# A third query-weight chunk kept on chip, paid for with one place of the expert-row ring

## The chip, the cores and the metric

The kernel runs on one core of one Trainium2 chip. The time is the device time of one execution in microseconds (us). The kernel before takes 3092.07 us, the median of three runs (3091.64 to 3093.28).

## The reference

One decoder layer in float32 over 1024 tokens of width 1024: a mixer (sliding-window attention in one half of the heads, gated DeltaNet in the other, one input and one output projection), a LayerNorm, and then PEER, a retrieval over 16384 single-neuron experts, with a second LayerNorm. What matters here is PEER, cut to its core:

```
q = (xb @ w_query).reshape(L, 8, 2, 128)
s = einsum('lhpd,hpkd->lhpk', q, sub_keys)
vals, idx = top_k(s, 16)
... candidates of the two halves, the 16 best of each head ...
u = expert_u[expert]; v = expert_v[expert]
h = gelu(einsum('ld,lhkd->lhk', xb, u))
out = einsum('lhk,lhkd->ld', h * gate, v)
```

Each token reads 8 x 16 = 128 experts, and each expert is a row of `u` and a row of `v`, 4 KB each. For all tokens that is 1.07 GB out of the memory of the chip, and no two tokens share a read.

## The kernel before, in words

**Blocks and rows.** The tokens are cut into eight blocks of 128, one token in each partition (the experts of a pair are laid out so that two rows together serve the block). A block needs 128 gathers, numbered j = 0 to 127 here and called rows. One gather is an indirect DMA that GpSimd issues (L541): it reads one u-v pair of 8 KB for each of the 128 partitions, 1.05 MB in all, and puts it into a place of `ring`. The ring has RING = 10 places of 8 KB in each partition; row j of block n goes to place (n x 128 + j) mod RING.

**What happens to a row.** VectorE waits for its landing and takes the dot product of its u half with the token (L1849, the function `experts` of VectorE). When both rows of a pair are done, ScalarE applies gelu and the gate and writes a small diagonal matrix for each row (L1329, L1332, L1336). PE then multiplies the diagonals by the v halves into the sums `expert_sum` (L1007); the last matmul of a row increments `added`. GpSimd, before it issues row j, waits for `added` to reach row j - RING (L536), and, at j = 0, 32, 64 and 96, for the expert numbers (`staged`, written on VectorE by `by_pair`, L1829). GpSimd does nothing else. `added` starts at RING, so the first ten rows wait for no other row.

**The order of the work.** All engines run the same list of marks (`EARLIER`, `NEXT_IN`, `AFTER_IN`, class `Marks`). At each mark the engine does one or two pairs of rows. The marks of the mixer of block n and of its queries take the pairs of block n - 1 (49 of 64 pairs); after the expert numbers of block n's first two heads are known, block n - 1 is closed (`turn_over`), and the other 15 marks, in which the input projection of the coming blocks is done, take the first pairs of block n itself. So in time a block's rows run: first the pass over the input weights, with much of VectorE's own work (top-k of the remaining heads); then attention, delta rule, output projection and LayerNorm of the next block; then its queries and the top-k of the first heads, which release the next block's gathers. The last block has no next block: after its own marks only its rows are left.

**The weights.** All weights are cut into 23 chunks of 1.05 MB (8 KB in each partition): chunks 0 to 10 are the input projection, 11 to 14 the output projection, 15 to 22 the queries of PEER (two heads' lists in two chunks). Two of them, 17 and 20 (`KEPT`), stay in `kept` after their first load. The others are loaded again for every block (the input chunks for every second block, which then serve two), in halves of 0.52 MB, into the two `chunk` tiles, which so hold four halves. The list of loads is `LOADS`; SyncE issues load g as soon as the half that lay in its place is used up (L498 to L500: it waits for `half_used` of load g - 4). PE waits for a half's arrival just ahead of its first matmul (`half_there`). In the queries a chunk is 32 matmuls of 128 columns (L614).

**The first block.** Before the first gather the ring is empty, so SyncE uses it for the first weights: there are EARLY = 2 + RING places, the two `chunk` tiles and the ring's places, and chunk number s of `STREAMED` goes to place s mod EARLY, after the chunk that lay there is used (L487 to L489). The kept chunks go straight into `kept` with no wait. At the first ten gathers GpSimd waits until the last chunk in that place is used (L549). The first output chunk, 11, is first read by matmuls set into the delta rule's gaps (`spare`).

The lines that the change touches:

```
RING = 10
KEPT = (IN_CHUNKS + OUT_CHUNKS + 2, IN_CHUNKS + OUT_CHUNKS + 5)
STREAMED = [c for c in range(CHUNKS) if c not in KEPT]
EARLY = 2 + RING * 2 * D // (KT * W)
...
ring = sb("ring", RING * 2 * D)
kept = sb("kept", len(KEPT) * KT * W)
...
pool.wait_ge(*added.at(n, j - RING + 1))
gather(n, j)
```

Of the kernel before, what the change touches and what calls it, by code (L numbers as in the profile page):

```python
# [46 lines left out]
IN_CHUNKS = (HEADS * HD + 2 * KV * HD + 4 * DH * DK) // W  # L47
OUT_CHUNKS = D // W
Q_CHUNKS = LISTS * P // W
CHUNKS = IN_CHUNKS + OUT_CHUNKS + Q_CHUNKS  # L50
RING = 10
PAIRS = SLOTS // 2
SPAN = P // 2
PART = SLOTS // 4
DIAGS = 4
KEPT = (IN_CHUNKS + OUT_CHUNKS + 2, IN_CHUNKS + OUT_CHUNKS + 5)
STREAMED = [c for c in range(CHUNKS) if c not in KEPT]
EARLY = 2 + RING * 2 * D // (KT * W)

# [6 lines left out]
def in_pass(n):  # L66

    two = [m for m in (n + 1, n + 2) if m < NB]
    kinds = [(kind, two, PASS_BANKS[t]) for t, kind in enumerate(FLAT_KINDS if n % 2 else CONV_KINDS)] if two else []
    if n == 0:  # L70
        kinds += [(kind, [1], (b,)) for kind, b in zip(FLAT_KINDS, (5, 3, 4))]
    return kinds
# [7 lines left out]
def _use(c, blocks, streamed, halves=(0, 1)):  # L80
    for half in halves:
        if streamed:
            LOADS.append((c, blocks[-1], half))
    for m in blocks:
        for half in halves:
            HALF_USED[c, m, half] = len(HALF_USED) + 1
            if streamed:
                LOAD_OF[c, m, half] = len(LOADS) - len(halves) + halves.index(half)
# [6 lines left out]
for _n in range(NB):  # L95
# [4 lines left out]
    for _c in range(IN_CHUNKS + OUT_CHUNKS, CHUNKS):  # L100
        _use(_c, [_n], _n > 0 and _c not in KEPT)
    for _kind, _blocks, _ in in_pass(_n):
# [90 lines left out]
def build(nc, io):  # L193
    ctx = ExitStack()
    with ctx:
        def sb(name, cols, dt=F32, parts=P):
            return ctx.enter_context(nc.sbuf_tensor(name, [parts, cols], dt))

        def sem(name):
            return ctx.enter_context(nc.semaphore(name))  # L200

        def signal(name, per_block=1, before=0):
            return Signal(sem(name), per_block, before)
# [27 lines left out]
        chunk = [sb(f"chunk{i}", KT * W) for i in range(2)]  # L231
        ring = sb("ring", RING * 2 * D)
        kept = sb("kept", len(KEPT) * KT * W)

# [48 lines left out]
        late_in = sem("late_in")  # L283
        kept_in = [sem(f"kept_in{i}") for i in range(len(KEPT))]
        early_in = [sem(f"early_in{i}") for i in range(EARLY)]
# [86 lines left out]
        late_gates = signal("late_gates", 1)  # L372
        gathered = [sem(f"gathered{i}") for i in range(RING)]
        dotted = signal("dotted", SLOTS)
# [3 lines left out]
        diag_ready = signal("diag_ready", SLOTS)  # L378
        added = signal("added", SLOTS, before=RING)
        sums_read = signal("sums_read", 1, before=1)  # L380
# [18 lines left out]
        def place(n, j):  # L399

            r = (n * SLOTS + j) % RING
            return ring[:, r * 2 * D:(r + 1) * 2 * D]

        def arrived(n, j):

            return gathered[(n * SLOTS + j) % RING], 16 * ((n * SLOTS + j) // RING + 1)

# [34 lines left out]
        def kept_chunk(c):  # L442
            i = KEPT.index(c)
            return kept[:, i * KT * W:(i + 1) * KT * W]
# [29 lines left out]
        def _(sp):  # L474
# [5 lines left out]
            for c in range(1, CHUNKS):  # L480
                if c == IN_CHUNKS:
                    sp.dma_start(x1[:, :], io["x"][0]).then_inc(x_loaded.sem, 16)
                if c in KEPT:
                    sp.dma_start(kept_chunk(c), io["weights"][c]).then_inc(kept_in[KEPT.index(c)], 16)
# [1469 lines left out]
```

## Time and profile before

| | |
|---|---|
| median of three runs | 3092.07 us |
| the profiled execution | 3092.87 us |
| its span (first to last instruction) | 3091.0 us |
| bytes that the DMA engines moved | 1235.90 MB, mean 400 GB/s |
| of these, the gathers' queue | 1073.81 MB, 84.0% of the 16 engines' span |
| and the queue of the weights and inputs | 154.32 MB, 12.7% |
| mean granted clock of TensorE | 0.88 of full speed |

The profile is of one execution. The span is the time from its first to its last instruction; the execution's own time is 1.9 us more. Busy times are per engine; the DMA share is the mean over the core's 16 DMA engines, and can stand a little above 1 in a short window. Times of rows are microseconds from the start of the span. "Idle before" is an engine's idle time ahead of an instruction, with what released it.

### The profile page before, as it was taken

What the parts mean: (1) busy time and instruction counts of PE and PEld (TensorE: products, weight loads), DVE (VectorE), ACT (ScalarE), POOL (GpSimd) and SP (SyncE); (2) the same over time, 40 slices, a digit from 0 to 9 for tenths busy, and PEclk for the clock granted to TensorE, in tenths of its full rate; (3) what the DMA queues carried; (4) which work ended last, traced back from release to release, by engine and by line L of the source; (5) the groups of instructions that cost most, each with busy time, mean ns of one, the idle gap of its engine ahead of it and who ended that gap; (6) DMA issues with size and microseconds to landing.
All of it is one profiled execution on the core that took longest, in us unless ns stands there. A gap on an engine that the chain in (4) does not pass through costs nothing.

```text
span 3091.0 us, 37872 instructions
## 1 busy us (share of the span) xinstructions
PE 2352.3 (76%) x11842; PEld 1330.6 (43%) x11842; DVE 2239.9 (72%) x5638; ACT 1121.6 (36%) x3530; POOL 1195.2 (39%) x1028
## 2 busy tenths in 40 slices
PE   8996878868788677877779778886778767785654
PEld 7773435424356343544346343542435434351111
DVE  5488656986679766897658966699657986678645
ACT  4123533254333533235322353224432363323222
POOL 0034452344423454234533345234443344434442
PEclk9998999989899898988989889988988889887777
DMA  8199999999999999999999999999999999999997
GB/s 350 42 383 412 420 421 406 412 413 420 420 408 418 417 420 420 397 407 419 420 419 404 416 420 421 407 399 413 420 420 404 418 418 420 420 372 421 410 421 323
DMA packets 189000, 1235.90 MB, mean 400 GB/s; under 512 B 21752, under 2 KB 21880, under 8 KB 54656
## 3 DMA queue, kind: packets, MB, share of 16 engines
q0 software_dynamic: 147456, 1073.81, 84.0%
q1 hardware_dynamic: 39168, 154.32, 12.7%
q10 hardware_dynamic: 2176, 5.36, 0.4%
q8 instruction: 95, 1.56, 0.2%
q14 instruction: 105, 0.86, 0.1%
HBM read 1229.21 MB, written 4.19 MB: 399 GB/s over the span
## 4 chain that ended last, share of the span: by engine, by line
DVE 32%; PE 29%; DMA 25%; ACT 6%; issue 5%; POOL 2%; DVEq 0%; POOLq 0%; SPq 0%; ACTq 0%
DMA ring<-in_uv,expert_used 24%; DVE ring L1849 14%; PE expert_sum L1007 13%; PE bank L614 7%; PE bank L621 2%; PE bank L603 2%; ACT diag L1336 2%; POOL ring L541 2%; DVE arena L1477 2%; DMA chunk<-in_weights 1%; DVE conv L1497 1%; DVE arena L1792 1%; DVE arena L1789 1%; DVE arena L1492 1%; DVE arena L1486 1%
## 5 line engine op out<-in xcount | busy, mean ns | idle before, releaser
L541 POOL DMA_INDIRECT ring<-in_uv,expert_used x1024 | 1195.0, 1167 | 1863.2 <-PE expert_sum L1007 1413.1
L1007 PE MATMUL expert_sum<-ring,diag 128*64 128x512 f32 x4096 | 1185.8, 708 | 639.1 <-ACT diag L1336 638.1
L1849 DVE CUSTOM_DVE_ANT_0 ring<-ring,x_pair 128x1024 f32<-128x1024 f32 x1024 | 1227.6, 1223 | 478.6 <-DMA ring<-in_uv,expert_used 472.8
L1007 PEld LDWEIGHTS expert_sum<-ring,diag 128*64 128x64 f32 x4096 | 312.3, 155 | 1261.0 <-issue 1246.4
L1329 ACT ACTIVATE h_raw<-h_raw 128x2 f32<-128x2 f32 x512 | 104.1, 203 | 1457.5 <-DVE h_raw L1849 1456.4
L1336 ACT ACTIVATE diag<-const,h_raw 128x64 f32<-128x64 f32 x1024 | 292.6, 332 | 4.9 <-PE expert_sum L1007 4.9
L1332 ACT ACTIVATE h_raw<-h_raw,gate_used 128x1 f32<-128x1 f32 x1024 | 245.6, 286 | 16.8
L614 PEld LDWEIGHTS bank<-oT,chunk 128*128 128x128 f32 x1344 | 152.7, 192 | 22.7 <-issue 22.7
L614 PE MATMUL bank<-oT,chunk 128*128 128x128 f32 x1344 | 158.6, 277 | 0.0
L1477 DVE MAX8 arena<-arena 128x8 f32<-128x128 f32 (+1 forms) x384 | 103.7, 325 | 32.6 <-ACT arena L1282 27.3
L603 PE MATMUL bank<-chunk,oT 128*128 128x256 f32 x464 | 110.0, 388 | 0.0
L603 PEld LDWEIGHTS bank<-chunk,oT 128*128 128x128 f32 x464 | 85.7, 191 | 41.1 <-issue 30.7
L614 PEld LDWEIGHTS bank<-o_cat,chunk 128*128 128x128 f32 x768 | 92.2, 200 | 21.2 <-issue 20.7
L621 PEld LDWEIGHTS bank<-arena 128*128 128x128 f32 x640 | 80.7, 202 | 41.4 <-issue 37.9
L614 PE MATMUL bank<-o_cat,chunk 128*128 128x128 f32 x768 | 96.8, 286 | 0.1
L1329 ACT ACT_TABLE_LOAD x74 | 94.9, 1283 | 5.2 <-DVE h_raw L1849 3.9
L621 PE MATMUL bank<-arena 128*128 128x128 f32 x640 | 90.5, 294 | 2.0 <-ACT arena L1236 0.6
L1849 DVE DVE_READ_ACCUMULATOR2_ANT h_raw<- 128x1 f32 x1024 | 83.9, 82 | 0.0
L1278 ACT COPY arena<-bank 128x512 f32<-128x512 f32 x32 | 18.7, 585 | 176.7 <-PE bank L614 176.7
L595 PE MATMUL bank<-chunk,o_cat 128*128 128x256 f32 x320 | 76.9, 392 | 7.2 <-DMA chunk<-in_weights 7.0
L1497 DVE SCALAR_TENSOR_TENSOR conv<-conv_in,conv_w,conv 128x128 f32<-128x128 f32 x288 | 77.8, 344 | 0.0
L614 PEld LDWEIGHTS bank<-xT_even,chunk 128*128 128x128 f32 x576 | 67.4, 196 | 13.7 <-issue 13.7
(276 smaller groups left out, 2621.6 us busy)
## 6 DMA issues: line engine op xcount, KB each, us to landing
chunk<-in_weights SPq DMA_DIRECT2D x228, 512.0 KB, 8.2
ring<-in_weights SPq DMA_DIRECT2D x17, 1024.0 KB, 23.9
ring<-in_uv,expert_used POOLq DMA_INDIRECT x1024, 15.5
chunk<-in_weights SPq DMA_DIRECT2D x4, 1024.0 KB, 20.4
x<-in_x SPq DMA_DIRECT2D x8, 512.0 KB, 14.6
out<-oT ACTq DMA_DIRECT2D x8, 512.0 KB, 9.2
o_cat<-in_xT SPq DMA_DIRECT2D x7, 512.0 KB, 14.6
xT_even<-in_xT SPq DMA_DIRECT2D x4, 512.0 KB, 10.0
```

The source lines that it names most:

```text
L541: pool.indirect_dma_start(out=place(n, j), out_offset=None, in_=io["uv"], in_offset=bass.IndirectOffsetOnAxis(ap=expert_used[:, j:j + 1], ...
L595: mm = pe.matmul(out, act[:, k, :], w[:, k % 4, :], start=(k == 0), stop=(k == KT - 1))
L603: mm = pe.matmul(out, act[:, k, :], w[:, k % 4, :], start=(k == ks[0]), stop=(k == ks[-1]))
L614: mm = pe.matmul(out, w[:, k % 4, i * P:(i + 1) * P], act[:, k, :], start=(k == 0), stop=(k == KT - 1))
L621: mm = pe.matmul(out[:, hs], lhsT[:, hs], rhs[:, hs], start=True, stop=True)
L1007: mm = pe.matmul(expert_sum[i][c * SPAN:(c + 1) * SPAN, :], diag[:, (j % DIAGS) * SPAN:(j % DIAGS + 1) * SPAN], place(n, j)[:, D + i * 512 ...
L1329: act.activation(h_raw[:, pair[0]:pair[1] + 1], h_raw[:, pair[0]:pair[1] + 1], ACT.Gelu).then_inc(gelued.sem, 1)
L1332: act.activation(h_raw[:, j:j + 1], h_raw[:, j:j + 1], ACT.Copy, scale=gate_used[:, j:j + 1]).then_inc(weighted.sem, 1)
L1336: act.activation(diag[:, (j % DIAGS) * SPAN:(j % DIAGS + 1) * SPAN], C["halves"], ACT.Copy, scale=h_raw[:, j:j + 1]).then_inc(diag_ready.s ...
L1477: ins = dve.max(values[:, one[part]], one[2])
L1497: stt(out=convo[:, t, :], in0=conv3[n % 2][:, t, k:k + P], scalar=conv_w[:, t * TAPS + k:t * TAPS + k + 1], in1=convo[:, t, :], op0=ALU.mu ...
L1849: dve.tensor_tensor_reduce(u, u, x_pair[:, (j % 2) * D:(j % 2 + 1) * D], 1.0, 0.0, ALU.mult, ALU.add, h_raw[:, j:j + 1]).then_inc(dotted.s ...
```

## The change

One more chunk is kept: chunk 15, the first of the query chunks, joins 17 and 20, so `kept` grows by 8 KB in each partition. The ring loses one place, also 8 KB in each partition. All else follows from the two constants: `STREAMED` has 20 chunks, EARLY is 11, `LOADS` has no entry for chunk 15, row j waits for row j - 9, and `added` starts at 9.

```
-RING = 10
+RING = 9
 PAIRS = SLOTS // 2
 SPAN = P // 2
 PART = SLOTS // 4
 DIAGS = 4
-KEPT = (IN_CHUNKS + OUT_CHUNKS + 2, IN_CHUNKS + OUT_CHUNKS + 5)
+KEPT = (IN_CHUNKS + OUT_CHUNKS, IN_CHUNKS + OUT_CHUNKS + 2, IN_CHUNKS + OUT_CHUNKS + 5)
 STREAMED = [c for c in range(CHUNKS) if c not in KEPT]
 EARLY = 2 + RING * 2 * D // (KT * W)
```

## Rows read from the trace of the kernel before

**Rows 1.** The page: busy us and share of each engine; 40 slices of the span.

```profile
PE 2352.3 (76%) x11842; PEld 1330.6 (43%) x11842; DVE 2239.9 (72%) x5638; ACT 1121.6 (36%) x3530; POOL 1195.2 (39%) x1028
...
DMA  8199999999999999999999999999999999999997
GB/s 350 42 383 412 420 421 406 412 413 420 420 408 418 417 420 420 397 407 419 420 419 404 416 420 421 407 399 413 420 420 404 418 418 420 420 372 421 410 421 323
```

**Rows 2.** The page: the chain that ended last, by engine and by line.

```profile
DVE 32%; PE 29%; DMA 25%; ACT 6%; issue 5%; POOL 2%; DVEq 0%; POOLq 0%; SPq 0%; ACTq 0%
DMA ring<-in_uv,expert_used 24%; DVE ring L1849 14%; PE expert_sum L1007 13%; PE bank L614 7%; PE bank L621 2%; PE bank L603 2%; ACT diag L1336 2%; POOL ring L541 2%; DVE arena L1477 2%; DMA chunk<-in_weights 1%; DVE conv L1497 1%; DVE arena L1792 1%; DVE arena L1789 1%; DVE arena L1492 1%; DVE arena L1486 1%
```

**Rows 3.** The page: DMA issues, KB each, median us from issue to landing.

```profile
chunk<-in_weights SPq DMA_DIRECT2D x228, 512.0 KB, 8.2
...
ring<-in_uv,expert_used POOLq DMA_INDIRECT x1024, 15.5
```

**Rows 4.** Windows of block 1: PE, PEld, DVE, ACT, POOL busy; clock; DMA; GB/s.

```profile
537.00:665.00 128.00, 92.10 (x390) 51.27 (x390) 120.49 (x366) 41.48 (x136) 50.37 (x46) 0.87 1.00 406
665.00:765.00 100.00, 80.81 (x388) 43.15 (x386) 68.05 (x134) 53.98 (x155) 45.10 (x39) 0.88 1.01 421
```

**Rows 5.** The waits of the whole span: us in total, times, longest.

```profile
POOL ring L541 <- PE expert_sum L1007: 1413.1, 413, 21.4
...
DVE ring L1849 <- DMA ring<-in_uv,expert_used: 472.8, 380, 3.5
```

**Rows 6.** Timeline of VectorE at row 125 of block 0.

```profile
529.69 1.23 DVE L1849 CUSTOM_DVE_ANT_0 ring<-ring,x_pair 128x1024 f32<-128x1024 f32 x1 [3.50 <-DMA ring<-in_uv,expert_used]
...
535.91 0.73 DVE L1829 CAST expert_used<-arena 64x16 uint32<-64x16 f32 x4
```

**Rows 7.** Row 0 of the last block: its issue, and that gather's time to landing.

```profile
2746.54 1.16 POOL L541 DMA_INDIRECT ring<-in_uv,expert_used  x1 [18.82 <-DVE expert_used L1829]
...
DMA to landing us min/median/max: 5.9/5.9/5.9
```

**Rows 8.** Timeline of GpSimd in block 1: rows 19 to 22, then 37 and 38.

```profile
588.51 0.94 POOL L541 DMA_INDIRECT ring<-in_uv,expert_used  x1 [0.30 <-issue]
594.45 0.94 POOL L541 DMA_INDIRECT ring<-in_uv,expert_used  x1 [5.00 <-PE expert_sum L1007]
595.68 0.94 POOL L541 DMA_INDIRECT ring<-in_uv,expert_used  x1 [0.30 <-issue]
601.75 1.07 POOL L541 DMA_INDIRECT ring<-in_uv,expert_used  x1 [5.13 <-PE expert_sum L1007]
...
637.43 1.95 POOL L541 DMA_INDIRECT ring<-in_uv,expert_used  x1 [0.30 <-issue]
649.96 0.94 POOL L541 DMA_INDIRECT ring<-in_uv,expert_used  x1 [10.58 <-PE expert_sum L1007]
```

**Rows 9.** Time to landing of the gathers issued at 588.51, 595.68 and 637.43.

```profile
DMA to landing us min/median/max: 10.5/10.5/10.5
...
DMA to landing us min/median/max: 11.0/11.0/11.0
...
DMA to landing us min/median/max: 17.5/17.5/17.5
```

**Rows 10.** Timeline in block 0: gathers of rows 29, 30; VectorE at row 29.

```profile
249.96 0.93 POOL L541 DMA_INDIRECT ring<-in_uv,expert_used  x1 [0.30 <-issue]
263.37 1.97 POOL L541 DMA_INDIRECT ring<-in_uv,expert_used  x1 [12.47 <-PE expert_sum L1007]
...
263.30 1.22 DVE L1849 CUSTOM_DVE_ANT_0 ring<-ring,x_pair 128x1024 f32<-128x1024 f32 x1
...
266.76 0.25 DVE L1818 TENSOR_REDUCE small<-gate 128x6 f32<-128x96 f32 x1 [2.23 <-ACT gate L1286]
```

**Rows 11.** The last block: the chain's piece of row 67; gather of row 68.

```profile
2911.30 12.54 DMA ring<-in_uv,expert_used
...
2920.01 0.94 POOL L541 DMA_INDIRECT ring<-in_uv,expert_used  x1 [7.77 <-PE expert_sum L1007]
```

More of the change, by code:

```diff
@@ L50 @@
 CHUNKS = IN_CHUNKS + OUT_CHUNKS + Q_CHUNKS
-RING = 10
+RING = 9
 PAIRS = SLOTS // 2
@@ L55 @@
 DIAGS = 4
-KEPT = (IN_CHUNKS + OUT_CHUNKS + 2, IN_CHUNKS + OUT_CHUNKS + 5)
+KEPT = (IN_CHUNKS + OUT_CHUNKS, IN_CHUNKS + OUT_CHUNKS + 2, IN_CHUNKS + OUT_CHUNKS + 5)
 STREAMED = [c for c in range(CHUNKS) if c not in KEPT]
```

## The prediction

> **What bounds the kernel now.** I read the page first: no engine is busy for more than 76% of the span, but the DMA strip shows nine tenths or more in nearly every slice from the fifth on, at some 420 GB/s [rows 1]. The chain that ended last alternates between a gather in flight, a dot product on DVE, and the expert matmuls on PE; the largest single item is the gather, with 24% [rows 2]. The issues say what fills the queues: 1024 gathers of 1.05 MB and 228 half chunks of weights of 0.52 MB; a gather lands 15.5 us (median) after its issue [rows 3]. So gathers normally queue behind one another. The windows say at what rate: 421 GB/s in the middle of block 1, when nothing but gathers moves, and 406 in the stretch before it, where VectorE is busy for 120 of 128 us [rows 4]. The waits show both sides of the ring: GpSimd waits 413 times for PE to free a place, VectorE 380 times for a row to land [rows 5].
>
> So each block has two regimes. From the first gather of a block's rows to about row 75 VectorE and PE set the pace, landed rows lie waiting, and the ring is full. From there to the next block's first expert numbers the transfers set it. At the end of block 0's rows VectorE waits 3.50 us for row 125, reads it at 529.69, and the numbers that release block 1's gathers are written by 536.64, 7.0 us later [rows 6]. What shortens the transfers ahead of that row shortens the block; what leaves the DMA engines idle earlier in it lengthens it.
>
> **The weights: 7 MB fewer.** Chunk 15 is now loaded once, in both kernels during the first block; the loads for blocks 1 to 7 fall away, 14 of the 228 half loads [rows 3], 7 x 2 x 0.524 = 7.34 MB. At 421 GB/s [rows 4] that is 17.4 us, 2.5 us in each of seven blocks. It is on the path: the load stands between the output projection's chunks and the other query chunks, just ahead of the stretch in which VectorE waits for rows, and the last such wait alone, 3.50 us [rows 6], is longer than 2.5 us. Before the seven blocks' wait for row 125 I find 3.5 us in four and 2.5 us in three. Bounds: 0 if VectorE met another wait at once, 17.4 us; I take all of it, since row 125's wait is the nearest row. PE reads the chunk from another tile, same matmuls, same number: nothing. SP issues 14 DMAs fewer, and later loads only move forward.
>
> **The first block's loads.** One early place fewer means that chunk 11 waits for chunk 0 to be used, and chunk 15 no longer waits. As many bytes move, and the first matmul on chunk 11 comes long after, in the delta rule's gaps. Nothing; if it were late, it could cost no more than one chunk's transfer, 2.5 us.
>
> **The ring: nine places.** A gather for row j now waits for row j-9. PE frees places in pairs, so the even rows keep their event and each odd row takes the event of its successor: one pair later. This is free as long as the row still has others ahead of it in the queue. It costs where the engines run dry first. The price of a lone gather, from issue to landing, is 5.9 us [rows 7]. So the test for every odd row is: issue of the next row, plus 5.9, against its landing now.
> - Block 1, rows 19, 21 and 37 [rows 8, 9]: row 19 would be issued at 594.45 instead of 588.51 and land at 600.4, against 588.51 + 10.5 = 599.0: 1.4 late. Row 21: 601.75 + 5.9 = 607.7 against 595.68 + 11.0 = 606.7: 1.0. Row 37: 649.96 + 5.9 = 655.9 against 637.43 + 17.5 = 654.9: 1.0. Row 51 gives 0.7 in the same way. These do not add up: a queue that is late by 1.4 is later at row 37 only if VectorE has been held up between. It is held up around row 47, where the rows arrive just in time, so row 51 comes on top: 2.0 us.
> - The same subtraction over all rows gives at most 2.6 in block 3 and 2.4 in block 5 (rows 19 and 21), with row 37 and 51 small again: 3.0 and 2.9 us with the same reasoning. Blocks 2, 4 and 6 show nothing above 0.2: 0.3 together.
> - Block 0, row 29: issued at 249.96, its place would be free only at the next event, 263.37. It lands at 269.3, where VectorE reads it at 263.30 now. VectorE's next work begins at 266.76 [rows 10], so it starts at 270.5, 3.7 late; a queue that has lost one row is 2.5 late. I take 3.0.
> - The last block, row 67: 2920.01 + 5.9 = 2925.9 against 2911.30 + 12.54 = 2923.84 [rows 11]: 2.1. After that the rows land 16 to 18 us after issue, and a queue one row shorter still has others waiting.
> Sum of the ring: 2.0 + 3.0 + 2.9 + 0.3 + 3.0 + 2.1 = 13.3 us. Lower bound: zero, if the startup of a gather hides better than in rows 7. Upper bound: two whole rows for each of blocks 1 to 6 (one in the pass, one after VectorE has been held up), 2 x 2.5 x 6 = 30, plus 3.7 and 2.5: 36 us. I take the value of the subtraction, which is nearest to rows of this kernel.
>
> A rule weighed against this. The lone gather takes 5.9 us from its issue, of which GpSimd's part is 1.2 [rows 7]. The Trainium skill (DMA: Bandwidth & Descriptors, Anatomy of one DMA) fits a gpsimd-issued DMA with 2.0 us plus the bytes at 436 GB/s, which gives an estimate of 4.4 us here; by that block 1 would lose nothing, the ring would cost some 5 us in all, and the time would be 3080. The measured row decides.
>
> **Sum.** -17.4 + 13.3 = -4.1 us. The profiled execution took 3092.87 (span 3091.0), 0.8 above the median of 3092.07; the difference is taken off the median: 3088.0 us. GpSimd's own instructions, 0.94 us for most gathers [rows 8], stay unchanged, and no new wait stands ahead of another queue: GpSimd issues nothing but gathers, so behind its later wait there is only the next gather.
>
> **Rivals.**
> 1. The tenth place was spare: the queue never runs dry because of it, and all of the weights' share is kept: 3092.1 - 17.4 = 3074.7. For it speak the 421 GB/s [rows 4] and the median landing of 15.5 us [rows 3]; against it rows 19 and 21 of block 1, which land 10.5 and 11.0 us after issue [rows 9] and so have less in hand, and the 406 GB/s of that stretch [rows 4]. Chance 0.15.
> 2. One row per block: at each dry spell the queue has delivered one row fewer, and VectorE turns that into time once in each block: 6 x 2.5 + 3.7 + 2.5 = 21 us, against 17.4: 3095.9. For it speaks that VectorE reads rows as they land in the middle of every block; against it that in blocks 2, 4 and 6 the subtraction leaves nothing. Chance 0.23.
> 3. Slower. After a late row VectorE is late, PE frees its places later, and the next odd row (51, 63) meets an engine that has run dry again; so the block pays twice. It decides from the point where rows 37 and 51 are both late by more than what VectorE had in hand, 1 to 2 us. Price 36 us: 3092.1 - 17.4 + 36 = 3110.7. For it: GpSimd's wait ahead of row 38 is 10.58 us long [rows 8]; against it: the lateness at 37 and 51 is 1.0 and 0.7. Chance 0.17. The Trainium skill (Perfetto Trace Analysis, Optimization Strategy) says that the same gap repeated on the engine that should be saturated can mean too little SBUF for the next tile; by that the ring should not be the one to shrink, and the repeated wait of GpSimd is such a gap, but the DMA engines, which are the saturated ones, show it only in part.
> That the change does nothing is excluded: the loads are gone from the list by its own code.
>
> **How the numbers follow.** My forecast, the subtraction, has 0.45, with its own range of 3082 to 3094. About 0.2% or 6.2 us is what a measurement of this kernel can tell from no change, so the edges are 3085.9 and 3098.3. Faster: rival 1 whole, and somewhat under half of the forecast's own: 0.15 + 0.19 = 0.34. Slower: rival 3 whole, and a fifth of rival 2: 0.17 + 0.05 = 0.22. The rest, 0.44, is no change. The range leaves out about half of rival 1 and the upper half of rival 3: 3076 to 3106.
>
> **What would show it.** Right: 214 half loads in place of 228; row 125's wait on VectorE still there; GpSimd's waits for PE longer in sum, though its gathers land sooner, at a median near 14 us; the 40 us stretches around 600, 650 and 2920 a few GB/s lower; the periods of blocks 2, 4 and 6 shorter by about 2.5 us, those of 1, 3 and 5 unchanged within 1 us; block 0 longer by some 0.5 us and the tail by 2. Wrong: odd blocks shorter by 2.5 too (rival 1), all blocks unchanged (rival 2), or the stretch from row 37 to row 75 longer by over 2.5 us in every block (rival 3).

## The result, and the profile after

The kernel after takes 3114.04 us in the median of its runs (3109.1 to 3117.4), beside 3093.28 us for the kernel before on the same chip; the ratio is 1.0050, with a 95% interval of 1.0036 to 1.0065. By the ratio it is 15.5 us slower, where the sum said 4.1 faster; the two medians, of five runs each, lie 20.8 us apart. Its time is above the forecast's range (3076 to 3106). Below, a cost or a gain in us is the ratio to the kernel before, run beside it on the same chip, times 3093, unless two medians are named. The traced execution took 3114.31 us, its span is 3112.4.

The page of the kernel after: busy time; GB/s in 40 slices; the bytes; then the chain that ended last, by engine and by line.

```profile
PE 2366.8 (76%) x11842; PEld 1333.7 (43%) x11842; DVE 2241.0 (72%) x5638; ACT 1120.6 (36%) x3530; POOL 1182.2 (38%) x1028
...
GB/s 348 41 381 414 420 421 400 393 405 420 420 405 404 413 414 420 387 395 420 421 419 389 394 420 421 401 378 407 419 420 401 407 399 420 420 369 419 403 421 321
DMA packets 186984, 1228.56 MB, mean 395 GB/s; under 512 B 21528, under 2 KB 21656, under 8 KB 52640
...
PE 37%; DMA 26%; DVE 24%; ACT 6%; issue 6%; POOL 1%; ACTq 0%; DVEq 0%; POOLq 0%; SPq 0%
DMA ring<-in_uv,expert_used 24%; PE expert_sum L1007 16%; DVE ring L1849 10%; PE bank L614 10%; PE bank L595 2%; PE bank L603 2%; ACT diag L1336 2%; PE bank L621 2%; DMA chunk<-in_weights 1%; DVE conv L1497 1%; DVE arena L1477 1%; PE bank L967 1%; POOL ring L541 1%; ACT h_raw L1329 1%; DVE oT L1867 1%
```

The work is the same but for the 7.34 MB fewer that moved: the busy times of VectorE and ScalarE stand within 1.1 us of [rows 1], and PE runs the same 11842 matmuls, busy 14.5 us longer at a mean granted clock of 0.876 for 0.880. The mean clock does not explain the loss: the kernel with the ring alone, below, had 0.888 in its traced execution, and that took 3121.47 us. The slices that touched 420 still do; the low ones are lower (slices 7 and 8: 400 and 393, where [rows 1] have 406 and 412). In the chain, the gathers keep their 24%, but VectorE's share went from 32 to 24% and PE's from 29 to 37% [rows 2]: the two lines that grew are the expert sums (13 to 16%) and L614, the query and projection matmuls (7 to 10%).

The issues of after (KB each, median us to landing):

```profile
chunk<-in_weights SPq DMA_DIRECT2D x214, 512.0 KB, 9.3
ring<-in_uv,expert_used POOLq DMA_INDIRECT x1024, 13.4
```

Fourteen half loads are gone, as foreseen (214 for 228). Gathers land 2.1 us sooner after their issue than in [rows 3], which is the shorter queue and no gain.

Windows of block 1 in after (PE, PEld, DVE, ACT, POOL busy; clock; DMA; GB/s), cut 2 us earlier than [rows 4] because its first gather is issued at 535.1 in place of 537.5:

```profile
535.00:663.00 128.00, 98.62 (x408) 54.04 (x407) 115.73 (x358) 42.05 (x132) 48.30 (x44) 0.85 0.98 389
663.00:763.00 100.00, 74.39 (x372) 39.45 (x374) 70.86 (x139) 53.28 (x154) 48.42 (x40) 0.91 1.01 421
```

The pure-gather stretch is untouched at 421 GB/s. The pass fell from 406 to 389: 17 GB/s over 128 us is 2.2 MB, two rows that were not delivered.

The waits of after, over the whole span:

```profile
POOL ring L541 <- PE expert_sum L1007: 1437.3, 408, 15.1
...
DVE ring L1849 <- DMA ring<-in_uv,expert_used: 504.2, 419, 4.6
...
DVE oT L1867 <- PE expert_sum L1007: 49.5, 8, 8.0
```

VectorE waits 31 us longer for rows than in [rows 5]. The third line is the surprise. L1867 is where VectorE closes a block with the last expert sums, once per block. In the kernel before it waited there for 24.3 us in all, now for 49.5:

```profile
DVE oT L1867 <- PE expert_sum L1007: 24.3, 8, 3.4
```

In before each of these waits is 2.9 to 3.4 us, and no run has a shorter one: it is the time that the last pair takes through ScalarE and PE.

GpSimd in block 1 of after; the lines are the gathers of rows 19 to 22, then 37:

```profile
595.45 0.94 POOL L541 DMA_INDIRECT ring<-in_uv,expert_used  x1 [5.49 <-PE expert_sum L1007]
596.69 1.27 POOL L541 DMA_INDIRECT ring<-in_uv,expert_used  x1 [0.30 <-issue]
602.75 0.94 POOL L541 DMA_INDIRECT ring<-in_uv,expert_used  x1 [4.79 <-PE expert_sum L1007]
603.99 1.00 POOL L541 DMA_INDIRECT ring<-in_uv,expert_used  x1 [0.30 <-issue]
...
653.17 0.94 POOL L541 DMA_INDIRECT ring<-in_uv,expert_used  x1 [10.56 <-PE expert_sum L1007]
```

The landing of the gather issued at 602.75:

```profile
DMA to landing us min/median/max: 9.8/9.8/9.8
```

Row 19 now heads the pair and bears the wait that row 20 bore in [rows 8], which is what the prediction described. But row 21 lands at 612.5, 9.8 us after its issue and not 5.9: half chunks of the input weights, and row 20, are in flight with it. With nine places and no half chunks in the pass (a run below) the same row takes 5.9. Row 37 is the step at its expected price: issued at 653.17, it lands at 658.79, 5.6 us later.

The kernel before had shown this price already. Row 0 of a block has all but no gather ahead of it: the one before lands within 0.3 us of its issue, or sooner. In the last block, where no half chunk is loaded beside it, it took the 5.9 us of [rows 7]; in block 1 it took 7.9, and in the blocks 1 to 6 whose landing the trace has, 7.8 to 8.5, each beside one half load in flight:

```profile
537.54 1.17 POOL L541 DMA_INDIRECT ring<-in_uv,expert_used  x1 [21.24 <-PE expert_sum L1007]
...
DMA to landing us min/median/max: 7.9/7.9/7.9
```

### The profile page after: what moved, and what is told of

The parts are those of the page before. It is cut to its first block, busy times and chain, and to the rows that moved or that the text cites. A ratio compares the mean times of both kernels' runs of the same rounds, so it can differ in the third digit from the quotient of the medians.

```text
span 3112.4 us, 37837 instructions
## 1 busy us (share of the span) xinstructions
PE 2366.8 (76%) x11842; PEld 1333.7 (43%) x11842; DVE 2241.0 (72%) x5638; ACT 1120.6 (36%) x3530; POOL 1182.2 (38%) x1028
## 4 chain that ended last, share of the span: by engine, by line
PE 37%; DMA 26%; DVE 24%; ACT 6%; issue 6%; POOL 1%; ACTq 0%; DVEq 0%; POOLq 0%; SPq 0%
DMA ring<-in_uv,expert_used 24%; PE expert_sum L1007 16%; DVE ring L1849 10%; PE bank L614 10%; PE bank L595 2%; PE bank L603 2%; ACT diag L1336 2%; PE bank L621 2%; DMA chunk<-in_weights 1%; DVE conv L1497 1%; DVE arena L1477 1%; PE bank L967 1%; POOL ring L541 1%; ACT h_raw L1329 1%; DVE oT L1867 1%
## 5 line engine op out<-in xcount | busy, mean ns | idle before, releaser
L541 POOL DMA_INDIRECT ring<-in_uv,expert_used x1024 | 1182.0, 1154 | 1900.1 <-PE expert_sum L1007 1437.3
L1007 PE MATMUL expert_sum<-ring,diag 128*64 128x512 f32 x4096 | 1199.8, 715 | 646.5 <-ACT diag L1336 645.4
L614 PEld LDWEIGHTS bank<-oT,chunk 128*128 128x128 f32 x1120 | 127.2, 192 | 17.0 <-issue 17.0
L614 PE MATMUL bank<-oT,chunk 128*128 128x128 f32 x1120 | 131.8, 277 | 0.0
L614 PEld LDWEIGHTS bank<-o_cat,chunk 128*128 128x128 f32 x768 | 89.6, 195 | 20.5 <-issue 20.1
L614 PE MATMUL bank<-o_cat,chunk 128*128 128x128 f32 x768 | 94.1, 281 | 0.1
L614 PEld LDWEIGHTS bank<-oT,kept 128*128 128x128 f32 x768 | 87.6, 192 | 12.3 <-issue 11.4
L614 PE MATMUL bank<-oT,kept 128*128 128x128 f32 x768 | 91.2, 277 | 0.7 <-ACT oT L1273 0.7
## 6 DMA issues: line engine op xcount, KB each, us to landing
ring<-in_uv,expert_used POOLq DMA_INDIRECT x1024, 13.4
```

Of the source, the lines that this page charges most:

```text
L541: pool.indirect_dma_start(out=place(n, j), out_offset=None, in_=io["uv"], in_offset=bass.IndirectOffsetOnAxis(ap=expert_used[:, j:j + 1], ...
L614: mm = pe.matmul(out, w[:, k % 4, i * P:(i + 1) * P], act[:, k, :], start=(k == 0), stop=(k == KT - 1))
L1007: mm = pe.matmul(expert_sum[i][c * SPAN:(c + 1) * SPAN, :], diag[:, (j % DIAGS) * SPAN:(j % DIAGS + 1) * SPAN], place(n, j)[:, D + i * 512 ...
```

## The experiments

Four questions: what does the ring cost alone, what do the weights bring alone, do the two add up, and which engine takes back what the weights bring. In the expectations, theory S says that a gather asked for late pays more where half chunks of weights share the DMA engines; theory P says that, because PE frees places in pairs, nine places are worth no more than eight.

### The ring alone

```
-RING = 10
+RING = 9
```

> Only the ring is changed (nine places, two kept chunks as before). Theory A (the ring's term was far too small, about 30 us instead of 13, and the weights gave about 9 us instead of 17): 3093 + 30 = 3123 us. Theory B (the ring costs more still, 38 us, and the weights gave their whole 17.4): 3131. Theory C (the ring cost the forecast 13 and the loss is in how the kept chunk shifts the order of the half loads): 3106.

Measured: 3119.68 us, 1.0063 [1.0046, 1.0081] of before: 19.5 us, not 13.3, and between the sizes of theories A and C. The periods between first gathers of blocks 1 to 6 grew by 3.8, 2.8, 3.6, 3.0, 6.7 and 3.0 us, block 0 shrank by 0.3 and the tail grew by 4.3. That is one trace of each kernel, 28.7 us apart in their spans, so the pattern is read from it and not the size. Blocks 2, 4 and 6, for which the row-by-row test had left 0.3 us together, pay like the others.

```
-RING = 10
+RING = 8
```

> The ring has eight places, two kept chunks as before. Theory A (each place is one row of 2.5 us less in the queue at each dry spell, so the cost grows with every place): twice the cost of nine places or more, 3093 + 60 = 3153 us or above. Rival P (pairs: with nine places only the odd row of a pair is asked for later, but PE needs both rows, so nine places are worth no more than eight): about the time of nine places, within 5 us.

Measured: 3170.58 us, 1.0236 [1.0215, 1.0256]: 73 us. The ninth place is worth 53 us and the tenth 20. P is refuted: nine places are far from worth only eight. The cost was expected at 60 us or above. One row of 2.5 us per block does not cover the ninth place: in the traces, eight places lose 13 us against nine in block 0 and 1.7 to 6.5 in each of blocks 1 to 6, and no run tells why.

The next pair leaves out the half loads of the input pass in blocks 1 to 7, with ten places and with nine:

```
-                for kind, blocks, _ in in_pass(n):
-                    for c in KINDS[kind]:
-                        for half in range(2):
-                            load(LOAD_OF[c, blocks[0], half])
...
+                if c < IN_CHUNKS and m > 0:
+                    return kept_chunk(KEPT[0]).rearrange("p (k c) -> p k c", k=KT)[:, ks, :]
```

> Ten places, two kept chunks, but the input projection's chunks of blocks 1 to 7 are not loaded: the pass reads a kept query chunk in their place (the input projection of those blocks is computed with wrong weights). 88 half loads or 46 MB fewer, 110 us of transfers. Serves as the base of the next run. If the transfers set the time everywhere: 3095 - 110 = 2985 us; since VectorE sets the pass, rather half of that, 3040.

> As the run before, with nine places. Theory S (the ring's cost in the pass, 2 to 6 us in each block by row 27, comes from the half chunks that share the engines with a row asked for late): with no half chunks in the pass, rows 19 to 27 are at most 0.5 us later than with ten places, and the whole ring costs 10 us or less. Rival (the cost is the row alone, wherever it stands): 20 us as with the loads, 2 us or more at row 27 of each block.

Measured: 3070.03 us (0.9907 [0.9887, 0.9926]) with ten places and 3091.64 (0.9978 [0.9966, 0.9990]) with nine, a difference of 21.6 us between the medians. S is right about the place and wrong about the sum. This is how much later than with ten places VectorE's dot products start, counted from their block's first gather, worked out from the timelines:

```
                     block    1     2     3     4     5     6
all loads, at row 27         2.0   2.8   1.7   2.0   5.7   2.4
all loads, at row 47         4.5   4.1   4.8   4.1   6.0   3.1
all loads, next first gather 3.8   2.8   3.6   3.0   6.7   3.0
no pass loads, at row 27     0.9  -0.1  -1.7  -0.1   0.1  -0.6
no pass loads, at row 47     3.8   3.1   0.4   2.4   2.7   2.0
no pass loads, next gather   3.1   5.0  -0.7   2.8   3.2   2.6
```

Without half chunks beside them, rows 19 and 21 cost next to nothing (row 27 is on time, or up to 0.9 us late), much as theory S wants. Yet by row 47 some 2 to 4 us are lost in five of the six blocks (block 3 loses 0.4), and the total is the same. This fits the prediction's second rival, priced there at 21 us: one row is missing in the queue when VectorE catches up with it, wherever it was lost. The pass loads themselves were a miss as well: leaving out 46 MB, 109 us of transfer at 421 GB/s, gave 29 us (0.93%), where 55 were expected.

### The weights alone

Ten places; chunk 15 is not loaded but taken from where chunk 17 is kept. The matmuls are the same.

```
-KEPT = (IN_CHUNKS + OUT_CHUNKS + 2, IN_CHUNKS + OUT_CHUNKS + 5)
+KEPT = (IN_CHUNKS + OUT_CHUNKS, IN_CHUNKS + OUT_CHUNKS + 2, IN_CHUNKS + OUT_CHUNKS + 5)
+LOADED = (IN_CHUNKS + OUT_CHUNKS + 2, IN_CHUNKS + OUT_CHUNKS + 5)
+SLOT = {c: LOADED.index(c) if c in LOADED else 0 for i, c in enumerate(KEPT)}
```

> Only the load of chunk 15 is taken away, the ring keeps its ten places: chunk 15 is read from the place of kept chunk 17, so the first two heads' queries are computed with the wrong weights and the experts chosen from them are others. Theory A: about half of the weights' share arrives, 3093 - 9 = 3084 us. Theory B: all of it, 3076. Theory C: no gain or a loss, 3093 or more, with the query stretch or the pass longer than before.

Measured: 3084.14 us, 0.9954 [0.9936, 0.9972]: 14.2 us gained, where the prediction took 17.4. Its traced execution is the longest of its six (3091.65), so the place of the loss is read from it and not the size:

```profile
DVE oT L1871 <- PE expert_sum L1011: 44.7, 8, 8.4
```

That is L1867 of the other kernels. The wait at the close of a block is 44.7 us, against 24.3 in before and 26.1 with nine places alone. So it comes with the missing load and not with the ring.

### Which engine takes it back

The trace of after at the end of block 2's rows. PE runs from 1234.48 with a single gap of 0.68 us (piece by piece, the matmuls of the query chunks with a row's expert sums between them) up to its last pieces:

```profile
1234.48 3.84 PE L614 MATMUL bank<-oT,kept 128*128 128x128 f32 x32
...
1279.26 1.94 PE L1007 MATMUL expert_sum<-ring,diag 128*64 128x512 f32 x8
1281.12 1.16 PE L967 MATMUL bank<-sub_keys,arena 128*128 128x128 f32 x8
1282.60 1.94 PE L1007 MATMUL expert_sum<-ring,diag 128*64 128x512 f32 x8 [0.32 <-ACT diag L1336]
```

The same place in the kernel before:

```profile
1227.47 3.84 PE L614 MATMUL bank<-oT,chunk 128*128 128x128 f32 x32
...
1274.11 1.16 PE L967 MATMUL bank<-sub_keys,arena 128*128 128x128 f32 x8
1277.40 1.94 PE L1007 MATMUL expert_sum<-ring,diag 128*64 128x512 f32 x8 [2.13 <-ACT diag L1336]
```

VectorE at the same place, in after (the expert numbers, then the close of block 2, then row 0 of block 3):

```profile
1272.98 0.72 DVE L1829 CAST expert_used<-arena 64x16 uint32<-64x16 f32 x4
...
1284.68 2.78 DVE L1867 SCALAR_TENSOR_TENSOR oT<-x_pair,expert_sum 64x512 f32<-64x512 f32 x4 [8.05 <-PE expert_sum L1007]
...
1294.29 1.23 DVE L1849 CUSTOM_DVE_ANT_0 ring<-ring,x_pair 128x1024 f32<-128x1024 f32 x1
```

and in before:

```profile
1272.89 0.72 DVE L1829 CAST expert_used<-arena 64x16 uint32<-64x16 f32 x4
...
1279.49 2.78 DVE L1867 SCALAR_TENSOR_TENSOR oT<-x_pair,expert_sum 64x512 f32<-64x512 f32 x4 [2.94 <-PE expert_sum L1007]
...
1289.20 1.22 DVE L1849 CUSTOM_DVE_ANT_0 ring<-ring,x_pair 128x1024 f32<-128x1024 f32 x1
```

The numbers are ready at the same time in both, so the gathers start at the same time (1274.5 and 1274.6). But PE enters this stretch at 1234.48 in place of 1227.47 and ends 5.2 us later, VectorE waits 8.05 us for it in place of 2.94, and row 0 of block 3 is taken up 5.1 us later. The granted clock of the stretch is 1.00 in both.

Block 2 is one of the two in which PE had most in hand. In block 5 of the kernel before the same place reads:

```profile
2379.47 1.16 PE L967 MATMUL bank<-sub_keys,arena 128*128 128x128 f32 x8
2380.95 1.94 PE L1007 MATMUL expert_sum<-ring,diag 128*64 128x512 f32 x8 [0.32 <-ACT diag L1336]
```

Over the blocks, from PE's first query matmul to the close, and PE's idle time before its last expert sums:

```
                 block    0     1     2     3     4     5     6
before, us to the close  52.1  50.5  52.0  50.2  51.0  50.2  50.2
before, PE's last idle    2.26  0.63  2.13  0.32  1.11  0.32  0.32
after, us to the close   50.2  50.2  50.2  50.2  50.2  50.2  50.2
after, PE's last idle     0.32  0.32  0.32  0.32  0.32  0.32  0.32
```

The kernel with the weights part alone has 50.2 and 0.32 in every block too. So 50.2 us is what PE needs for the stretch, and once the load is gone PE alone sets it. What PE had in hand in before is what stood above 0.32: 0 to 1.9 us per block, 4.9 us in all seven. The missing load was to give 2.5 us per block.

If PE takes the gain back, it must return when PE has less to do in that stretch. So the next four kernels leave out three of every four matmuls of chunk 15 (of the four terms that each half adds to a sum only the last is computed), in before, in after, with the weights part alone and with the ring part alone:

```
+                        first = c == IN_CHUNKS + OUT_CHUNKS
+                        for k in ks[-1:] if first else ks:
```

> The kernel before, but 12 of the 16 matmuls on chunk 15 are left out in every block (the first two heads' queries are then sums over a quarter of the width, and the experts chosen are others): about 2.8 us less work for TensorE in the query stretch of each block, nothing else moved. Theory Q (before the change, that stretch is set by the transfers, VectorE waiting for rows): no change, within 6 us of 3095. Rival (TensorE sets it already): 7 x 2.8, about 20 us faster, 3075.

> The changed kernel with the same 12 of 16 matmuls on chunk 15 left out. Theory Q (with the chunk's load gone, TensorE is what ends the query stretch; VectorE runs ahead, and waits at the block's end for the last expert sums, which gives back part of the weights' gain): 15 to 20 us faster than the changed kernel's 3114, so 3095 to 3099, and the wait ahead of the read of the expert sums falls from 49.5 us back towards 24. Rival: no change from 3114, that wait comes from late rows.

> Ten places, chunk 15 not loaded again (read from the place of kept chunk 17), and 12 of the 16 matmuls on it left out in every block; the first two heads' queries are computed wrongly. Theory Q (TensorE held back part of the weights' gain): with the matmuls gone the whole transfer time of 17 us arrives, 1.0021 - 0.0056 = 0.9965 of the kernel before or less, about 3081 us. Rival (the gain is limited by something else): no more than the 0.46% of the run without the load alone, measured from 1.0021: 0.9975 or more.

> Nine places, two kept chunks, and the same 12 of 16 matmuls on chunk 15 left out. The ring's cost should not hang on TensorE's query stretch: 1.0021 + 0.0065 = 1.0086 of the kernel before, 3122 us. Rival (TensorE's lateness is part of what the ring costs): 1.0050 or less.

Measured, as ratios to the kernel before:

```
                 all matmuls              with the matmuls of chunk 15 left out
before           1                        1.0021 [1.0011, 1.0031]  3104.57 us
ring alone       1.0063 [1.0046, 1.0081]  1.0091 [1.0070, 1.0111]  3124.05 us
weights alone    0.9954 [0.9936, 0.9972]  0.9935 [0.9915, 0.9955]  3077.29 us
both             1.0050 [1.0036, 1.0065]  0.9990 [0.9978, 1.0003]  3094.67 us
```

Less work for PE makes the kernel before no faster, even 0.2% slower, and the ring alone 0.3% slower, its two intervals overlapping; it makes the kernel after 19 us faster. The weights alone gain 6 us by it, and there the two intervals overlap. So PE's part is shown where both changes are made, and not clear of the noise with the weights alone. From kernel to kernel with fewer matmuls the missing loads are worth 0.86% (1.0021 to 0.9935, 27 us) beside ten places and 1.01% (1.0091 to 0.9990, 31 us) beside nine, in place of 0.46% and 0.13%. That is more than the 17.4 us that their transfer takes: these two steps start from kernels that leaving the matmuls out had made 0.2 and 0.3% slower, which less work for PE does not explain. The ring costs 0.70% with fewer matmuls, and 0.55% (17 us) beside the missing loads, where with all matmuls it costs 0.96% (0.9954 to 1.0050, 30 us) beside them. The wait at the close of a block, in the traces of both parts with fewer matmuls and of the ring alone:

```profile
DVE oT L1868 <- PE expert_sum L1008: 26.0, 8, 4.3
```

```profile
DVE oT L1867 <- PE expert_sum L1007: 26.1, 8, 4.2
```

In the two kernels that still load chunk 15 this wait rises with fewer matmuls, to 33.7 us in before and 30.9 with the ring alone. PE is idle there before its last expert sums, for 3.7 us in block 0 of the first of them, so that wait is not by itself a sign that PE is the bound; the 50.2 us above are.

The timelines tell the same by block: from a block's first gather to VectorE's dot product of row 0, and the mean of the six periods between the row 0 of blocks 1 to 7:

```
                 to row 0, us    mean period, us   with matmuls left out
before           14.7 to 14.9    368.2             14.7 to 16.5    369.8
ring alone       14.7 to 16.1    372.2             14.7 to 16.5    373.2
weights alone    16.5 to 20.0    368.5             14.7 to 15.7    366.0
both             16.5 to 19.7    371.4             14.7 to 16.1    368.7
```

With all matmuls the weights take nothing off the mean period at ten places in these traces (0.3 us is added), and 0.8 us at nine; with fewer matmuls they take off 3.8 and 4.5. A miss that is left: why before is slower with fewer matmuls. Chunk 15 is used up sooner, so the next half loads are asked for sooner and stand ahead of the rows behind row 112; VectorE takes up row 117 0.6 to 1.7 us later, counted from row 112, in each of blocks 1 to 6. That fits, and no run isolates it.

### The trade the other way, and the change once more

Eleven places, and one kept chunk (17):

```
-RING = 10
+RING = 11
-KEPT = (IN_CHUNKS + OUT_CHUNKS + 2, IN_CHUNKS + OUT_CHUNKS + 5)
+KEPT = (IN_CHUNKS + OUT_CHUNKS + 2,)
```

> The trade the other way: eleven places and one kept chunk (17), chunk 20 loaded for every block. Theory R (each place is worth the rows that the queue is short of at each dry spell, and ever less as the ring grows: 50 us from eight to nine, 20 from nine to ten): the eleventh gives 6 to 10 us, the chunk costs 14 to 17, so 5 to 10 us slower than before. Rival (the places are still worth 20 us each): 5 us faster.

> The changed kernel again, beside the others on one chip: 1.005 of the kernel before, which is 0.33% above the product of the ring alone (1.0063) and the load alone (0.9954). If the parts only add, 1.002.

Measured: 3111.48 us (1.0049 [1.0029, 1.0069]) and 3113.71 us (1.0053 [1.0034, 1.0073]). The change repeats its result. The trade the other way is as slow, and worse than expected, since PE now waits for the loads that it has to share the engines for:

```profile
DVE oT L1867 <- PE expert_sum L1007: 56.1, 8, 8.4
...
PEld bank L614 <- DMA chunk<-in_weights: 28.5, 20, 3.2
...
PE bank L614 <- DMA chunk<-in_weights: 24.7, 16, 3.0
```

So of the ways to split these places, ten and two is the best one tried. Three kept chunks beside ten places, the version that the weights part points to, was not run with the right weights.

## Why the prediction was wrong

The sum was -4.1 us and the measured ratio gives +15.5, which is 19.6 us apart: two terms of the sum failed, the weights' and the ring's. By the ratios: the ring 19.5 for 13.3, 6.2 more; the weights 14.2 for 17.4, 3.2 less; and 10.2 that neither part costs alone (the two alone multiply to 1.0017, both together are 1.0050). That last piece carries the uncertainty of three ratios, each of some 0.15 to 0.2%, or about 9 us together, so it is barely clear of zero; the repeat, 1.0053, supports it.

- **What bounds the kernel now** named two regimes, VectorE and PE in the pass, transfers from row 75 on. That held for the pass and the middle. It left out a third: the last 50 us of a block's rows, in which PE has 0 to 1.9 us in hand before VectorE must wait for it. With the load gone the stretch took 50.2 us in every block. This step is the likely reason of the too large gain of the weights alone, and it is shown for the two parts together: with three of four matmuls of chunk 15 left out the changed kernel is at 0.9990, 3 us faster than before, and the ring beside the missing loads costs 17 us in place of 30.
- **The weights: 7 MB fewer.** The step that failed here is "the last such wait alone, 3.50 us, is longer than 2.5 us", and so the whole 17.4 was taken. The wait of VectorE says how much VectorE could gain, and not whether the next engine can follow. The transfers did run ahead: between row 112 and the next first gather, blocks 0 to 6 of the kernel with the weights alone are 3.3 to 4.8 us shorter than before. The take-up of the next row 0, 1.8 to 5.1 us later, gave it back. The lower bound named just this case ("if VectorE met another wait at once"); no rival was built on it.
- **The first block's loads** cost nothing that can be seen: the gathers of block 1 start at 535.1 in place of 537.5. The first gather of all comes 1.8 us later, at 159.5, but over all runs it lies between 154 and 160, in no order of the kernels.
- **The ring: nine places.** The step that failed is the test "issue of the next row, plus 5.9, against its landing now", in two ways. The 5.9 us, taken from the last block, is the price on empty queues. It holds at row 37 (5.6); row 0 of blocks 1 to 6 took 7.8 to 8.5 beside half chunks in before, and row 21 took 9.8 in after. The Trainium skill (DMA: Bandwidth & Descriptors, Anatomy of one DMA) would put a gather at an estimated 4.4 us; none of these rows agrees, and the error goes the way that makes a short ring look cheap. And the test asks of each row whether it is late, where the cost is one row less in the queue when VectorE catches up with it: removing the half chunks made row 27 nearly punctual and left the cost at 21.6 us, so the second way is the one that counts. VectorE reads row 19 of block 1 at 610.1 in before, 11 us after it lands: its lateness alone could not have held VectorE up.
- **Block 0, row 29** was read right and mis-sized: in after it is issued at 260.83 and lands at 269.46, where 263.37 and 269.3 were forecast, and VectorE waits 2.30 us for it; but with the ring alone the block is not longer at all (-0.3 for 3.0), perhaps because the transfers of its later rows are the later bound, which no run isolates. **The tail** cost 4.3 us for 2.1 with the ring alone: row 68 is late like row 67.
- **Rivals.** For the ring the second rival came nearest (21 us; 19.5 and 21.6 measured), but its total is in part luck: it put 15 us on blocks 1 to 6, 3.7 on block 0 and 2.5 on the tail, and the traces have 22.9, -0.3 and 4.3. The third forecast slower, at 3110.7, near the measured 3114, but for another reason. It wanted 36 us from a block that pays twice, with rows 37 to 75 longer by over 2.5 us in every block; in after that stretch is between 1.3 us shorter and 2.4 longer. The ring did cost 30 us beside the missing loads, and 17 of them are left when PE has less to do.
- **What would show it.** 214 loads, the median landing (13.4 for 14) and the longer waits of GpSimd came as written, and so did row 125's wait in block 0 (3.16 us); in blocks 1 to 6 that wait fell from 2.5 to 3.5 us to 1.1 to 2.4. The periods did not: blocks 2, 4 and 6 grew by 0.7, 4.3 and 1.3 us where they were to shrink by 2.5, and blocks 1, 3 and 5 by 1.9, 3.2 and 6.5 where they were to stay. Block 0 is 4.2 us shorter, not 0.5 longer, and the tail grew by 6, not 2.

What stays open is why the missing loads are worth 14 us beside ten places and only 4 beside nine while PE has all its matmuls. In the traces PE reaches its query stretch, counted from the block's first gather, 4.0 us later with the ring alone, 3.4 with the weights alone and 7.3 with both (means of blocks 1 to 6), so there the parts add and no further piece is seen. But the trace of the weights alone is of its longest execution, 7.5 us above the median, and where the faster ones gained is not on record.

## What to carry to other kernels

Before a saving is booked in full, look for the engine that ends the stretch next. It need not be the one whose wait is seen; an engine that runs nearly without a gap there takes back what goes beyond its own slack (0 to 1.9 us per block here, for 2.5 saved). Read that slack in every block, not in one, and run the kernel with some of that engine's work left out. Price a shorter queue by what it has not delivered when the reader catches up with it, at least one transfer per cycle, and not by asking of each transfer whether it comes late; the next place down cost more than twice as much here. Take the price of a lone transfer from the stretch in question, with what shares the engines there. And run both halves of a trade alone before crediting their sum.

## What the runs showed of the hardware

- A lone gather of 1.05 MB took 5.4 to 6.0 us from issue to landing on idle DMA engines (both kernels without the pass loads), and 7.8 to 8.5 us beside half loads of 0.52 MB (row 0 of blocks 1 to 6 in before).
- The value of a place falls steeply: 53 us from eight to nine, 20 from nine to ten. An eleventh, bought with a kept chunk, did not pay for the chunk's seven more loads.
- In the pass, where VectorE is busy for 120 of 128 us [rows 4], bytes are worth little: 46 MB, 109 us of transfer, gave 29 us.
